# A fused two-block forward pass: the preparation of its chunked recurrence, put in another order

## The chip, the cores and the metric

The kernel runs on one core of one Trainium2 chip. The metric is the device time of one execution in microseconds (us), the median of several runs. Engines are named as the profile names them: PE is TensorE's matmuls and PEld its weight loads, DVE is VectorE, ACT is ScalarE, POOL is GpSimd, SP is SyncE.

## The reference, cut to what matters

Two transformer-like blocks run one after the other on 1024 tokens of width 1024. The first has sliding-window attention beside a recurrence (a time mix with a state per head), an output product, and a gated feed-forward stage. The second has three kinds of attention. The change lies in the preparation of the first block's recurrence:

```python
w_log = -softplus(-(w0 + tanh(zw) @ w_decay_up)) - 0.5
decay = exp(-exp(w_log))
a = sigmoid(a0 + za @ w_iclr_up)
g = sigmoid(zg) @ w_gate_up
kk = (k * k_k).reshape(B, S, H, N)
kk = kk / maximum(sqrt(sum(kk * kk, axis=-1, keepdims=True)), 1e-12)
k = k * (1.0 + (a - 1.0) * k_a)
def step(state, inp):                      # scanned over the 1024 tokens, 8 heads of 64
    sa = einsum('bhvk,bhk->bhv', state, -kk_t)
    state = state * w_t + sa * (kk_t * a_t) + v_t * k_t
    return state, einsum('bhvk,bhk->bhv', state, r_t)
```

Two elementwise products over all 1024 tokens are what the change cuts up: the mixed key k * (1 + (a - 1) k_a), and the scaled key kk * a.

## The kernel before, in words

Every engine has its own instruction stream, written out by hand, and semaphores order the streams. Channels lie on partitions: the 512 channels of the recurrence are four tiles of 128 partitions, m = 0 to 3, each 1024 tokens wide. On DVE and ACT the helper `InOrder` drains the engine between an operation and the next one, so their operations run strictly one after the other, and nearly all of them carry the helper's line, L152, in the trace.

**Preparation (L2613 to L2625 on DVE).** For each m, DVE runs a prefix scan into `cum`, the normalised key `kkn`, the mixed key (in place in `proj`) and the scaled key (in place in `kka`). ACT feeds it: `rates(m)` writes `ut` and `kka` (two sigmoids, event `lora_sig`), `key_mix(m)` writes `tt_` (event `lora_mix`). PE feeds both: `low_rank(m)` for the sigmoids and `spread` for the key norms (event `kinv_bc`, after `kkn_done` of the tile before). Before the last `spread`, PE runs `turned_masks()`, which transposes five level masks from `rmask` into PSUM bank 0; ACT copies these and their mirror images into `lmask` in ten operations (L1831 to L1838), between the sigmoid of `proj[:, 19, :]` and `key_mix(3)`. Then ACT loads the table for exponentials and computes `decays(0)`.

**Recurrence.** The tokens are 16 chunks of 64, and a software-pipelined loop runs over n from -4 on DVE and ACT and from -2 on PE, to 16. For chunk c, ACT writes the exponentials (`decays(c)`, event `ch_exp`), DVE multiplies them with keys and receptance (`prepare_a`, `prepare_b`, event `ch_prep`; `receptance_keys`), PE makes four pieces of products (`prep_piece(c, 0)` to `(c, 3)`, events `ch_mm`), DVE masks them (`m1`, two predicated copies into `xx`, event `ch_masked`, and `m2`), and ten `level_piece`s of PE, with copies by ACT (`y_copy`) and predicated copies by DVE (`level_in`, which reads `lmask`), invert a triangular matrix; four `state_piece`s carry the state. The order within round n is fixed on each engine. On DVE, round n = -3 prepares chunk 0 and clears `y_sb` and `st`; n = -2 masks chunk 0 and prepares chunk 1; n = -1 masks chunk 1, does the first two levels of chunk 0 and prepares chunk 2. DVE waits for `lmask_done` before n = -4, PE before n = -2. POOL writes identities into `xx` (L639), the first four as soon as `kkn_done` reaches 4.

Of the kernel before, what the change touches and what calls it, by code (L numbers as in the profile page):

```python
# [15 lines left out]
P = 128  # L16
# [146 lines left out]
def build(nc, dr, stop=99):  # L163
    with ExitStack() as ctx:
# [653 lines left out]
        def _(pe):  # L818
# [165 lines left out]
            def low_rank(m):  # L984

                if m:
                    pe.wait_ge(S("lora_sig"), m)
                for h in range(2):
                    t = slice(h * 512, (h + 1) * 512)
                    mm(ps[:, h, :], par("w_lora", m * P, P, 0, 64), proj[0:64, 18, t], start=True, stop=True)  # L990
                    last = mm(ps[:, 2 + h, :], par("w_lora", m * P, P, 64, P), proj[64:P, 18, t], start=True, stop=True)
                last.then_inc(S("lora_mm"), 1)

            def turned_masks():

                pe.wait_ge(S("lora_sig"), 4)
                pe.wait_ge(*landed("rmask_in"))
                for l in range(5):
                    for q in (slice(0, 64), slice(64, 128)):
                        last = mm(ps[q, 0, l * RC:(l + 1) * RC], rmask[q, (4 + l) * RC:(5 + l) * RC],  # L1000
                                  par("ident")[q, q], start=True, stop=True)
                last.then_inc(once("lmask_mm")[0], 1)

# [37 lines left out]
            low_rank(1)  # L1041
            values(NB - 1)
            for m in range(1, 4):
                if m == 3:
                    turned_masks()
                pe.wait_ge(S("kkn_done"), m)
                spread(sm["kinv"], m, 6).then_inc(S("kinv_bc"), 1)
                if m < 3:
                    low_rank(m + 1)


            pe.wait_ge(S("kkn_done"), 4)
# [106 lines left out]
                                      start=False, stop=True)  # L1159
                    last.then_inc(S("o_mm"), 1)  # L1160

            pe.wait_ge(*once("lmask_done"))
            for n in range(-2, N_CHUNK + 1):
                for k in range(5):
                    if 0 <= n - 1 and k < 4:
                        state_piece(n - 1, k)
                    if 0 <= n + 1 < N_CHUNK:
                        level_piece(n + 1, k)
                    if 0 <= n < N_CHUNK:
                        level_piece(n, k + 5)  # L1170
                    if n + 2 < N_CHUNK and k < 4:
                        prep_piece(n + 2, k)
# [507 lines left out]
        def _(eng):  # L1680
# [122 lines left out]

            rates(2)
            key_mix(2)
            rates(3)
            fn(proj[:, 19, :], proj[:, 19, :], ACT.Sigmoid).then_inc(S("lora_act"), 1)

            def decays(c):

# [17 lines left out]
            def late(n):  # L1828
                return 0 <= n < N_CHUNK

            act.wait_ge(*once("lmask_mm"))  # L1831
            for l in range(5):
                h = 2 << l
                for x, src in enumerate((lower(ps[:, 0, l * RC:(l + 1) * RC], h),
                                         upper(rmask[:, (4 + l) * RC:(5 + l) * RC], h))):
                    i_ = copy(lmask[:, l, x, :].rearrange("p (m n w) -> p m n w", m=4, w=h),
                              src.unsqueeze(1).to_broadcast([P, 4, HC // h, h]))
            i_.then_inc(once("lmask_done")[0], 1)  # L1838
            key_mix(3)
            eng.preload_act_table_set("natural_log_exp_and_others")  # L1840
            act.wait_ge(S("cum_done"), 4)
            for n in range(-4, N_CHUNK + 1):
                if n == -1:
                    act.wait_ge(S("st_upd"), 1)
                if n >= 1:
                    act.wait_ge(S("rhs_mm"), n)
                    copy(rhs[:, :, :], ps[:, 6, 0:256]).then_inc(S("rhs_cp"), 1)
                if early(n):
                    y_copy(n + 1, 0)
                if late(n):  # L1850
                    y_copy(n, 3)
                if 0 <= n + 2 < N_CHUNK:
                    act.wait_ge(S("ch_mm"), 4 * (n + 2) + 2)
                    act.wait_ge(S("ch_masked"), n + 3)
                    copy(b_tok[:, (n + 2) % 4, :, :], ps[:, 1, 256:]).then_inc(S("ch_btok"), 1)
                if early(n):
                    y_copy(n + 1, 1)
                if 0 <= n + 2 < N_CHUNK:
                    act.wait_ge(S("ch_mm"), 4 * (n + 2) + 3)
                    copy(vk_tok[:, (n + 2) % 4, :, :, :], ps[:, 2, :].rearrange("p (x m c) -> p x m c", x=2, m=4))\  # L1860
                        .then_inc(S("ch_tok"), 1)
                if n >= 1:
                    act.wait_ge(S("o_mm"), n)
                    copy(o1[:, :, (n - 1) * RC:n * RC], ps[:, 7, 0:256].rearrange("p (m t) -> p m t", t=RC))\
                        .then_inc(S("o_cp"), 1)
                if late(n):
                    y_copy(n, 4)
                if early(n):
                    y_copy(n + 1, 2)
                if n + 4 < N_CHUNK:  # L1870
                    decays(n + 4)


            act.wait_ge(S("st_upd"), N_CHUNK + 1)
# [608 lines left out]
        def _(eng):  # L2483
# [128 lines left out]
            ts(sm["kn"], sm["kn"], 1e-12, None, ALU.max)  # L2612
            reciprocal(sm["kinv"], sm["kn"]).then_inc(once("kinv")[0], 1)  # L2613
            memset(e_neg[:, :, :, 0:1], 1.0)
            dve.wait_ge(*landed("smask_in"))
            for m in range(4):
                dve.wait_ge(S("lora_sig"), m + 1)
                scan(cum[:, m, :], smask[:, :], ut[:, m % 2, :], 0.0, ALU.mult, ALU.add).then_inc(S("cum_done"), 1)
                dve.wait_ge(S("kinv_bc"), m + 1)
                stt(kkn[:, m, :], proj[:, 10 + m, :], par("k_k", m, 1), pair(6), ALU.mult, ALU.mult).then_inc(S("kkn_done"), 1)  # L2620
                dve.wait_ge(S("lora_mix"), m + 1)
                tt(proj[:, 10 + m, :], proj[:, 10 + m, :], tt_[:, m % 2, :], ALU.mult)
                dve.wait_ge(S("kkn_done"), m + 1)
                tt(kka[:, m, :], kka[:, m, :], kkn[:, m, :], ALU.mult)


            dve.wait_ge(*landed("rmask_in"))
# [39 lines left out]
            def late(n):  # L2667
                return 0 <= n < N_CHUNK

            dve.wait_ge(*once("lmask_done"))  # L2670
            for n in range(-4, N_CHUNK + 1):
                new = 0 <= n + 2 < N_CHUNK
                c = n + 2
                if late(n):
                    level_in(n, 2)
                if new:
                    dve.wait_ge(S("ch_mm"), 4 * c + 1)
                    tt(m1[:, c % 4, :, :], ps[:, 0, :].rearrange("p (m c) -> p m c", c=2 * RC), m_ar, ALU.mult)
                if n >= 1:
                    dve.wait_ge(S("u_mm"), n)  # L2680
                    vcopy(u_sb[:, :, :], ps[:, 6, 256:].rearrange("p (m c) -> p m c", c=RC)).then_inc(S("u_cp"), 1)
                if early(n):
                    level_in(n + 1, 0)
                if new:
                    dve.wait_ge(S("xx_id"), c + 1)
                    copy_pred(xx[:, c % 4, 1, :, 1::2], near(1), m1[:, c % 4, :, 1:RC:2])
                    dve.wait_ge(S("ch_mm"), 4 * c + 2)
                    copy_pred(xx[:, c % 4, 0, :, 0::2], near(0), ps[:, 1, 0:128].rearrange("p (m c) -> p m c", c=HC))\
                        .then_inc(S("ch_masked"), 1)
                if n >= 1:  # L2690
                    s = (n - 1) % 2
                    dve.wait_ge(S("ds_mm"), n)
                    tt(st[:, 1 - s, :, :], st[:, s, :, :], ps[:, 6, 0:256].rearrange("p (m c) -> p m c", c=RC), ALU.add)
                    tt(st[:, 1 - s, :, :], st[:, 1 - s, :, :], e_neg[:, (n - 1) % 5, :, RC:].to_broadcast([P, 4, RC]),
                       ALU.mult).then_inc(S("st_upd"), 1)
                if late(n):
                    level_in(n, 3)
                if 0 <= n + 3 < N_CHUNK:
                    prepare_a(n + 3)
                if early(n):  # L2700
                    level_in(n + 1, 1)
                if 0 <= n + 3 < N_CHUNK:
                    prepare_b(n + 3)
                if new:
                    dve.wait_ge(S("ch_mm"), 4 * c + 4)
                    tt(m2[:, c % 4, :, :], ps[:, 3, :].rearrange("p (m c) -> p m c", c=2 * RC), m_ar, ALU.mult)\
                        .then_inc(S("ch_m2"), 1)
                if late(n):
                    level_in(n, 4)
                if 0 <= n + 3 < N_CHUNK:  # L2710
                    receptance_keys(n + 3)
                if n == -3:
                    dve.wait_ge(S("att_out"), 16)
                    memset(y_sb[:, :, :, :], 0.0)
                    memset(st[:, 0, :, :], 0.0).then_inc(S("st_upd"), 1)
# [673 lines left out]
```

## Time and profile before

| | |
|---|---|
| Median of 3 runs | 2454.03 us (2453.65 to 2455.99) |
| Profiled execution | 2456.69 us, of which its span is 2454.9 us |
| PE busy | 2363.5 us, 96% of the span |
| DVE busy | 1389.8 us, 57% |
| ACT busy | 939.0 us, 38% |
| POOL busy | 1294.0 us, 53% |
| Mean granted clock of TensorE | 0.983 of full speed |

Busy shares are means over stages with different limits. All times below are counted from the start of the span. A granted clock of 1.00 is TensorE's upper level, 2.4 GHz, and 0.50 its lower one, 1.2 GHz.

### The profile page before, as it was taken

Reading aid. Unit: us, or ns where it says so; the run is one execution under the profiler, and the core shown is the slowest. Engines: PE = TensorE matmul, PEld = TensorE weight load, DVE = VectorE, ACT = ScalarE, POOL = GpSimd, SP = SyncE. Lnnn points to the kernel's source line nnn. Section 1 sums busy time; section 2 is a strip of 40 time slices with the busy share of each in tenths; the row PEclk is TensorE's granted clock in tenths of the full one; section 3 lists DMA queues with packets and bytes.
Section 4 is the critical chain, followed back from the end, with each engine's and each line's share of the span. In section 5 each row is a group of like instructions: output and inputs, shape, how many; then the busy total and the mean of one; then the engine's idle time right before and its main releaser. Section 6 shows DMA issues by size and latency. Waiting matters only on the chain.

```text
span 2454.9 us, 45626 instructions
## 1 busy us (share of the span) xinstructions
PE 2363.5 (96%) x17622; PEld 1881.5 (77%) x17622; DVE 1389.8 (57%) x1747; ACT 939.0 (38%) x1418; POOL 1294.0 (53%) x768
## 2 busy tenths in 40 slices
PE   7999979999999999999999999999999999998798
PEld 5777769996877788888888877887877777773367
DVE  4377685556257666666665434564454366655464
ACT  3133352222335444444444212232252135557641
POOL 3332100001666677777777789789676445530045
PEclk9999999999999999999999999999999999999999
DMA  4311000000432333333332655465321111122033
GB/s 146 80 37 34 27 16 4 5 4 19 146 113 94 120 111 111 108 115 116 110 107 92 234 199 189 168 209 186 130 92 62 45 48 48 53 73 86 1 118 122
DMA packets 106616, 231.79 MB, mean 94 GB/s; under 512 B 7368, under 2 KB 46664, under 8 KB 106312
## 3 DMA queue, kind: packets, MB, share of 16 engines
q1 hardware_dynamic: 82496, 169.89, 20.8%
q10 hardware_dynamic: 23944, 59.46, 7.5%
q8 instruction: 122, 2.00, 0.4%
q14 instruction: 54, 0.44, 0.1%
HBM read 190.52 MB, written 38.80 MB: 93 GB/s over the span
## 4 chain that ended last, share of the span: by engine, by line
PE 73%; DVE 9%; ACT 6%; POOL 5%; issue 3%; DMA 3%; ACTq 0%; DVEq 0%; POOLq 0%; SPq 0%
PE ps L834 11%; PE ps L1310 6%; PE ps L1311 6%; PE ps L1312 6%; PE ps L1467 6%; PE ps L930 5%; PE ps L1439 4%; PE ps L1490 3%; PE ps L1348 2%; PE ps L1350 2%; PE ps L1351 2%; DMA w_raw<-wall 2%; POOL w_lo L621 2%; ACT ab L152 2%; POOL w_hi L618 2%
## 5 line engine op out<-in xcount | busy, mean ns | idle before, releaser
L618 POOL TENSOR_TENSOR w_hi<-w_raw,small 128x1024 fp32r<-128x1024 f32 x156 | 305.9, 1961 | 738.4 <-PE ps L834 274.6
L621 POOL TENSOR_TENSOR w_lo<-w_raw,w_hi 128x1024 fp32r<-128x1024 f32 x156 | 431.2, 2764 | 12.3
L683 POOL TENSOR_TENSOR slot_lo<-scr,slot_hi 128x512 fp32r<-128x512 f32 x116 | 160.6, 1395 | 85.5 <-ACT slot_hi L152 85.5
L834 PE MATMUL ps<-x_hi,w_hi 128*128 128x512 f32 x448 | 176.0, 402 | 5.3 <-POOL w_lo L621 2.3
L834 PE MATMUL ps<-x_lo,w_hi 128*128 128x512 f32 x448 | 172.1, 393 | 0.0
L834 PE MATMUL ps<-x_hi,w_lo 128*128 128x512 f32 x448 | 172.0, 393 | 0.0
L152 ACT ACTIVATE slot_hi<-scr 128x512 fp32r<-128x512 f32 x116 | 73.4, 633 | 195.6 <-POOL scr L693 77.7
L1310 PE MATMUL ps<-t_hi,slot_hi 128*128 128x512 f32 x348 | 135.5, 389 | 0.4 <-ACT p L152 0.4
L1311 PE MATMUL ps<-t_lo,slot_hi 128*128 128x512 f32 x348 | 135.4, 389 | 0.0
L1312 PE MATMUL ps<-t_hi,slot_lo 128*128 128x512 f32 x348 | 135.4, 389 | 0.0
L639 POOL COPY xx<-rmask 128x512 f32<-128x512 f32 x16 | 11.8, 749 | 227.5 <-PE ps L1133 174.6
L152 DVE SCALAR_TENSOR_TENSOR cg<-ps,cst,cg 128x1023 f32<-128x1023 f32 (+1 forms) x60 | 76.9, 1282 | 68.2 <-ACT cg L152 62.5
L152 DVE TENSOR_TENSOR x_lo<-f_raw,x_hi 128x1024 fp32r<-128x1024 f32 x30 | 54.8, 1825 | 101.1 <-ACT x_hi L152 100.8
L152 DVE TENSOR_TENSOR f_lo<-f_raw,f_hi 128x1024 fp32r<-128x1024 f32 x32 | 61.7, 1928 | 81.4 <-ACT f_hi L152 81.3
L834 PEld LDWEIGHTS ps<-x_hi,w_hi 128*128 128x128 f32 x448 | 85.1, 190 | 29.1 <-POOL w_lo L621 5.8
L1348 PE MATMUL ps<-f_hi,w_hi 128*128 128x512 f32 x256 | 103.1, 403 | 0.3 <-DVE f_lo L152 0.3
L1351 PE MATMUL ps<-f_hi,w_lo 128*128 128x512 f32 x256 | 100.8, 394 | 0.0
L1350 PE MATMUL ps<-f_lo,w_hi 128*128 128x512 f32 x256 | 100.8, 394 | 0.0
L152 DVE TENSOR_TENSOR zz<-proj,e 128x256 f32<-128x256 f32 x112 | 72.8, 650 | 47.6 <-ACT e L152 35.4
L834 PEld LDWEIGHTS ps<-x_hi,w_lo 128*128 128x128 f32 x448 | 85.0, 190 | 18.5
L834 PEld LDWEIGHTS ps<-x_lo,w_hi 128*128 128x128 f32 x448 | 85.1, 190 | 16.9 <-issue 0.2
L1310 PE MATMUL ps<-x_hi,slot_hi 128*128 128x512 f32 x232 | 91.7, 395 | 5.7 <-DVE w L152 5.5
(389 smaller groups left out, 6471.9 us busy)
## 6 DMA issues: line engine op xcount, KB each, us to landing
w_raw<-wall SPq DMA_DIRECT2D x191, 512.0 KB, 3.5
f_raw<-f_spill SPq DMA_DIRECT2D x62, 512.0 KB, 4.5
f_spill<-cg SPq DMA_DIRECT2D x30, 512.0 KB, 3.4
v_raw<-wall SPq DMA_DIRECT2D x29, 512.0 KB, 3.5
ada_w<-wada ACTq DMA_DIRECT2D x24, 512.0 KB, 3.9
fill_spill<-stage ACTq DMA_DIRECT2D x24, 256.0 KB, 2.0
x_in<-xT ACTq DMA_DIRECT2D x8, 512.0 KB, 8.8
x<-xT ACTq DMA_DIRECT2D x8, 512.0 KB, 4.2
```

What stands on the lines that cost most here:

```text
L152: return emit(*args, **kw)
L618: nc.gpsimd.tensor_tensor(w_hi[:, u, :, :], w_raw[:, u, :, :], sm["one"].unsqueeze(2).to_broadcast([P, KT, P]), ALU.mult).then_inc(S("w_hi ...
L621: nc.gpsimd.tensor_tensor(w_lo[:, u, :, :], w_raw[:, u, :, :], w_hi[:, u, :, :].bitcast(F32), ALU.subtract).then_inc(S("w_split"), 1)
L683: tt_p(slot_lo[i][:, :, :], src, slot_hi[i][:, :, :].bitcast(F32), ALU.subtract).then_inc(later("s_lo")[0], 1)
L834: last = mm(ps[:, 2 * u + h, :], w[:, u, k, :], x[:, k, h * 512:(h + 1) * 512], start=(k == 0 and w is w_hi and x is hi), stop=(k == KT - ...
L1310: mm(up_bank(q, b), w1[:, k, :], hi[:, k, :], start=(fresh and k == 0), stop=False, skip_group_check=True)
L1311: mm(up_bank(q, b), w1[:, k, :], lo[:, k, :], start=False, stop=False, skip_group_check=True)
L1312: last = mm(up_bank(q, b), w2[:, k, :], hi[:, k, :], start=False, stop=(k == 3), skip_group_check=True)
L1348: mm(down_bank(dg, d), w_hi[:, u, 2 * d + k, :], hi[:, k, :], start=(j == 0 and k == 0), stop=False, skip_group_check=True)
L1350: mm(down_bank(dg, d), w_hi[:, u, 2 * d + k, :], lo[:, k, :], start=False, stop=False, skip_group_check=True)
L1351: last = mm(down_bank(dg, d), w_lo[:, u, 2 * d + k, :], hi[:, k, :], start=False, stop=(j == N_STEP - 1 and k == 1), skip_group_check=True)
L1467: last = mm(ps[:, 7, :], w[:, g % 2, k, :], x[:, k, h * 512:(h + 1) * 512], start=(k == 0 and w is w_hi and x is x_hi), stop=(k == KT - 1 ...
```

## The change

On PE, `turned_masks` moves behind the last `spread` and writes PSUM bank 5 instead of bank 0; the wait for `lmask_done` moves from ahead of n = -2 to n = -1. On ACT, the sigmoid of `proj[:, 19, :]` moves ahead of `rates(3)`, `key_mix(3)` follows `rates(3)` directly, and the ten mask copies move behind `decays(1)`. On DVE, the mixed keys of m = 2, 3 and the scaled keys of all m are computed for the first four chunks (256 tokens) ahead of the loop; the other 768 tokens follow at the end of round n = -3 (two mixed keys, ahead of the clearing of `y_sb` and `st`) and of round n = -2 (four scaled keys). DVE's wait for `lmask_done` moves to n = -1.

```diff
@@ PE, turned_masks
-                        last = mm(ps[q, 0, l * RC:(l + 1) * RC], rmask[q, (4 + l) * RC:(5 + l) * RC],
+                        last = mm(ps[q, 5, l * RC:(l + 1) * RC], rmask[q, (4 + l) * RC:(5 + l) * RC],
@@ PE, before the loop
             for m in range(1, 4):
-                if m == 3:
-                    turned_masks()
                 pe.wait_ge(S("kkn_done"), m)
                 spread(sm["kinv"], m, 6).then_inc(S("kinv_bc"), 1)
                 if m < 3:
                     low_rank(m + 1)
+            turned_masks()
@@ PE, the loop
-            pe.wait_ge(*once("lmask_done"))
             for n in range(-2, N_CHUNK + 1):
+                if n == -1:
+                    pe.wait_ge(*once("lmask_done"))
@@ ACT, before the loop
             key_mix(2)
+            fn(proj[:, 19, :], proj[:, 19, :], ACT.Sigmoid).then_inc(S("lora_act"), 1)
             rates(3)
-            fn(proj[:, 19, :], proj[:, 19, :], ACT.Sigmoid).then_inc(S("lora_act"), 1)
+            key_mix(3)
...
-            act.wait_ge(*once("lmask_mm"))
-            for l in range(5):
-                h = 2 << l
-                for x, src in enumerate((lower(ps[:, 0, l * RC:(l + 1) * RC], h),
-                                         upper(rmask[:, (4 + l) * RC:(5 + l) * RC], h))):
-                    i_ = copy(lmask[:, l, x, :].rearrange("p (m n w) -> p m n w", m=4, w=h),
-                              src.unsqueeze(1).to_broadcast([P, 4, HC // h, h]))
-            i_.then_inc(once("lmask_done")[0], 1)
-            key_mix(3)
+            def level_masks():
+
+                act.wait_ge(*once("lmask_mm"))
+                for l in range(5):
+                    h = 2 << l
+                    for x, src in enumerate((lower(ps[:, 5, l * RC:(l + 1) * RC], h),
+                                             upper(rmask[:, (4 + l) * RC:(5 + l) * RC], h))):
+                        i_ = copy(lmask[:, l, x, :].rearrange("p (m n w) -> p m n w", m=4, w=h),
+                                  src.unsqueeze(1).to_broadcast([P, 4, HC // h, h]))
+                i_.then_inc(once("lmask_done")[0], 1)
+
             eng.preload_act_table_set("natural_log_exp_and_others")
@@ ACT, the loop
                 if n + 4 < N_CHUNK:
                     decays(n + 4)
+                if n == -3:
+                    level_masks()
@@ DVE, before the loop
+            NEAR = 4 * RC
+            far = slice(NEAR, T)
+            def mixed(m, t):
+                tt(proj[:, 10 + m, t], proj[:, 10 + m, t], tt_[:, m % 2, t], ALU.mult)
+            def scaled_keys(m, t):
+                tt(kka[:, m, t], kka[:, m, t], kkn[:, m, t], ALU.mult)
-                tt(proj[:, 10 + m, :], proj[:, 10 + m, :], tt_[:, m % 2, :], ALU.mult)
+                mixed(m, slice(0, T if m < 2 else NEAR))
-                tt(kka[:, m, :], kka[:, m, :], kkn[:, m, :], ALU.mult)
+                scaled_keys(m, slice(0, NEAR))
@@ DVE, the loop
-            dve.wait_ge(*once("lmask_done"))
             for n in range(-4, N_CHUNK + 1):
+                if n == -1:
+                    dve.wait_ge(*once("lmask_done"))
...
                 if 0 <= n + 3 < N_CHUNK:
                     receptance_keys(n + 3)
+                if n == -3:
+                    for m in (2, 3):
+                        mixed(m, far)
+                if n == -2:
+                    for m in range(4):
+                        scaled_keys(m, far)
                 if n == -3:
                     dve.wait_ge(S("att_out"), 16)
                     memset(y_sb[:, :, :, :], 0.0)
```

## Rows read from the trace of the kernel before

**Rows 1.** The chain that ended last, 300 to 372 us: start, length, what.

```profile
334.35 1.24 ACT tt__81 L152
...
338.97 0.57 DVE ar L152
...
352.25 0.66 PE ps L1107 x16
```

**Rows 2.** Timeline of DVE ahead of the loop: start, length, ..., [idle before, releaser].

```profile
309.11 0.69 DVE L152 TENSOR_TENSOR proj<-raw 128x511 f32<-128x511 f32 x1
...
317.19 1.23 DVE L152 TENSOR_TENSOR kka<-kka,kkn 128x1024 f32<-128x1024 f32 x1
319.12 2.29 DVE L152 TENSOR_TENSOR_SCAN cum<-smask,ut 128x1024 f32<-128x1024 f32 x1 [0.70 <-ACT kka L152]
...
331.83 2.29 DVE L152 TENSOR_TENSOR_SCAN cum<-smask,ut 128x1024 f32<-128x1024 f32 x1
334.22 1.28 DVE L152 SCALAR_TENSOR_TENSOR kkn<-proj,cst,ps 128x1024 f32<-128x1024 f32 x1
335.62 1.62 DVE L152 TENSOR_TENSOR proj<-proj,tt__81 128x1024 f32<-128x1024 f32 x1
337.32 1.48 DVE L152 TENSOR_TENSOR kka<-kka,kkn 128x1024 f32<-128x1024 f32 x1
```

**Rows 3.** The same view, DVE in the loop's first rounds.

```profile
338.97 0.57 DVE L152 SCALAR_TENSOR_TENSOR ar<-kkn,e_neg 128x256 f32<-128x256 f32 x1 [0.18 <-ACT e_pos L152]
...
341.38 0.42 DVE L152 TENSOR_TENSOR proj<-proj 128x256 f32<-128x256 f32 x1
...
343.44 0.69 DVE L152 TENSOR_TENSOR m<-ps,rmask 128x512 f32<-128x512 f32 x1 [0.51 <-PE ps L1064]
...
344.97 0.45 DVE L152 COPY_PREDICATED xx<-rmask,ps 128x128 f32<-128x128 uint32 x1 [0.32 <-PE ps L1073]
345.52 0.43 DVE L152 SCALAR_TENSOR_TENSOR ar<-kkn,e_neg 128x256 f32<-128x256 f32 x1
...
348.82 0.69 DVE L152 TENSOR_TENSOR m<-ps,rmask 128x512 f32<-128x512 f32 x1
349.58 0.72 DVE L152 COPY_PREDICATED xx<-lmask,ps 128x256 f32<-128x256 uint32 x1
```

**Rows 4.** Timeline of ACT, 324 to 346 us.

```profile
324.81 1.24 ACT L152 ACTIVATE tt__81<-kka,small,cst 128x1024 f32<-128x1024 f32 x1
...
327.19 1.11 ACT L152 ACTIVATE ut<-ps,cst 128x1024 f32<-128x1024 f32 x1 [1.15 <-PE ps L991]
328.38 1.11 ACT L152 ACTIVATE kka<-ps,cst 128x1024 f32<-128x1024 f32 x1
329.57 1.06 ACT L152 ACTIVATE proj<-proj 128x1024 f32<-128x1024 f32 x1
330.71 0.28 ACT L152 ACTIVATE lmask<-ps 128x128 f32<-128x128 f32 x1
...
345.51 0.38 ACT L152 ACTIVATE b_tok<-ps 128x256 f32<-128x256 f32 x1 [6.67 <-DVE xx L152]
```

**Rows 5.** Timelines of POOL and PE, 322 to 348 us.

```profile
335.56 4.46 POOL L639 COPY xx<-rmask 128x512 f32<-128x512 f32 x4 [52.88 <-DVE kkn L152]
...
330.42 3.21 PE L1009 MATMUL ps<-cst,small 128*64 128x128 f32 x32
341.44 1.97 PE L1064 MATMUL ps<-ar,b_ch 64*64 64x128 f32 x16 [7.81 <-DVE k_ch L152]
...
347.50 1.09 PE L1064 MATMUL ps<-ar,b_ch 64*64 64x128 f32 x16 [0.32 <-DVE k_ch L152]
```

**Rows 6.** Windows: stretch, length, busy time of PE, PEld, DVE, ACT, POOL, clock, DMA.

```profile
344.00:344.50 0.50, 0.50 (x14) 0.50 (x14) 0.43 (x2) 0.00 (x0) 0.00 (x0) 0.50 0.00 0
...
345.00:345.50 0.50, 0.50 (x24) 0.50 (x22) 0.42 (x1) 0.00 (x0) 0.00 (x0) 1.00 0.00 0
...
353.00:367.00 14.00, 14.00 (x442) 13.98 (x440) 9.12 (x19) 5.00 (x14) 0.00 (x0) 1.00 0.01 4
```

## The prediction

> **What bounds the kernel now.** I read the chain of waits first. After the attention it runs through ACT and DVE, from the loop's first preparation through DVE, and from 352.25 us on it is PE's without a break for the whole recurrence [rows 1]. The windows agree: from 353 us PE is busy 14.00 of 14.00 us at a granted clock of 1.00 [rows 6]. What happens before 352 us can therefore do one thing to the end: set when PE's unbroken stretch starts. Whatever that start shifts by, the end should shift by, since later stages wait for the recurrence's results.
>
> Next I asked which engine sets that start. The chain names ACT, whose sigmoid, ten mask copies, `key_mix(3)` and table load follow each other without idle time from 328.38 us [rows 4]. But the chain names only the last wait. DVE's timeline shows that DVE was as late: from the scan at 319.12 us to the first operation of the loop at 338.97 us every row follows the one before, and the only idle time worth naming is 0.18 us [rows 2, 3]. Up to the mask product of chunk 1 at 348.82 us there are two more waits for PE, 0.51 and 0.32 us [rows 3]. So **two engines bound the preparation together**, and relieving ACT alone gives nothing; what counts is how DVE's row of work up to 348.82 us grows or shrinks.
>
> That product is the mark I follow. Behind it come the first `level_in` of chunk 0 at 349.58 us [rows 3], the level piece of PE that reads it, a copy by ACT, and PE's stretch from 352.25 us [rows 1]: 3.43 us from mark to stretch, all of it ordered behind the mark.
>
> **The change part by part.** *Mask copies, ACT.* They leave ACT's path to the first exponentials (from 330.71 us, ten, up to `key_mix(3)` at 334.35 us: 3.6 us [rows 1, 4]). In the new place they come behind `decays(1)`, at about 334.5 us, and end near 338.1 us; ACT's next work, `b_tok` of chunk 0, waited 6.67 us for DVE [rows 4] and starts after 343 us in the new order too. Cost nothing; without that cover, at most 3.6 us.
>
> *The sigmoid, ACT.* It fills the 1.15 us in which ACT waited for PE's `low_rank(3)` [rows 4], but takes 1.06 us after `key_mix(2)` ends at 326.05 us, so the rmask transfer (issued by ACT just ahead of `ut`) and the rates of m = 3 start about 0.4 us later. The second sigmoid ends at 329.9 us instead of 329.49 us, and the last scan waits for it.
>
> *Turned masks, PE.* The last `spread` no longer waits for rmask's transfer and the transposes. It ended at 333.63 us [rows 5], would start at 328.5 us now and is ready long before `kkn` of m = 3. This is needed: with the scan 1.9 us earlier, the old end would hold `kkn`. The mask's bank 5 is first used by chunk 1's levels, behind PE's new wait. Both moved waits for `lmask_done` stand at about 343 us (PE) and 350 us (DVE), where the masks have been done since 338 us: free.
>
> *Near and far products, DVE.* A 256-wide product took 0.42 us [rows 3], 511-wide 0.69 us, 1024-wide 1.23 us [rows 2]. No 768-wide one is in the trace; its price lies between 0.69 and 1.23 us, and I take 0.96 us, on the straight line through the three rows. From one operation's end to the next one's start pass about 0.075 us. Then:
> - Scaled key of m = 0: 0.81 us less before the scan of m = 1. DVE already waited 0.70 us there for ACT [rows 2], so this only lengthens the wait. Its far part is then work added behind that wait: 0.96 + 0.075 = 1.04 us (0.77 to 1.31).
> - The other five cut products (mixed m = 2, 3; scaled m = 1, 2, 3) each cost 0.42 + 0.96 + 0.075 - 1.23 = 0.225 us more in two parts than in one: 1.13 us (-0.2 to 2.5).
> - New waits: the scan of m = 2 starts at about 324.76 us, 0.1 us after DVE is free; that of m = 3 at 329.94 us, 0.4 us after: 0.5 us.
> - Given back: 0.10 of the 0.18 us, and the excess over the usual gap in the two waits for PE, 0.43 and 0.24 us, because the far products of round -3 run while PE makes chunk 0's pieces: 0.77 us. Also 0.1 us, if POOL's four identity copies, which lie beside DVE's last products (1.62 and 1.48 us where 1.23 us is usual [rows 2, 5]), start at 333.7 us and meet shorter ones.
>
> The schedule that follows: scan of m = 3 at 329.9 us (331.83 before [rows 2]), its `kkn` at 332.3 us, the near products up to 334.9 us, chunk 0's preparation at 335.1 us instead of 338.97 us, that is **3.9 us earlier**. PE starts chunk 0's pieces at 337.6 us. But DVE then does two far products (2.1 us) before its clearing and chunk 0's masks, which come at 341.5 us (343.44 before [rows 3]), chunk 1's preparation from 343.4 us, and four far products (4.1 us) before the mark. The mark comes at 348.82 + 1.04 + 1.13 + 0.5 - 0.87 = **350.6 us, 1.8 us later** (bounds 0.2 to 3.4). The early start is given back within two rounds, because the far products were put ahead of the mark and not behind it, where DVE is idle 5 of 14 us [rows 6].
>
> *TensorE's clock.* Today PE is idle 7.81 us before chunk 0's first piece, which then takes 1.97 us; the same piece of chunk 1 takes 1.09 us after 0.32 us of idle [rows 5]. The granted clock was 0.50 (1.2 GHz) up to 344.5 us, 3.1 us after PE began, and 1.00 (2.4 GHz) from 345 us [rows 6]. In the new order PE has done all it can of chunks 0 and 1 by about 348 us and waits for the mark's `level_in`, done at 352.1 us: about 4 us idle right ahead of its unbroken stretch. If the clock falls there, up to 3.1 us of work run at half speed, 1.55 us lost at most; as part falls on PE's own wait for ACT and the rise may come sooner, I take 0.9 us (0 to 1.6). The Trainium skill ("TensorE: Matmul & The Clock Gate", "What's actually happening") says that "the default state is throttled, and activity releases the throttle"; that speaks against a change that puts an idle hole ahead of dense work. By that rule the 0.9 us is due, and without it the sum would be 1.8 us alone; no row here shows a hole of 4 us, so it stays open.
>
> **Sum.** 1.8 + 0.9 = 2.7 us later: 2456.69 + 2.7 = 2459.4 us for the profiled execution. That one lay 2.7 us above the median of the runs, 2454.03 us, so the median should come to **2456.7 us** (bounds 0.2 to 5.0 us: 2454.2 to 2459.0). A measurement of this kernel can tell about 0.2%, 4.9 us, from no change, so this is no difference that can be told.
>
> **The rivals.** *One: ACT's chain alone was the bound.* Then the 3.9 us by which chunk 0 starts earlier reach PE's stretch: 2450.1 us. For it speaks that the chain of waits names ACT; against it, that DVE has no idle time to give up in those rows, and that six far products stand in order ahead of the mark. Even so it would be 0.16%. To pass 0.2% PE would have to gain a further 1 us of clock.
>
> *Two: the lower clock lasts.* PE's work from 337.6 to 352 us comes in small pieces with holes, so TensorE may enter the loop at 1.2 GHz and hold it through round 0, 14 us of dense work [rows 6]. Half of that is 7 us on top of 1.8 us: 2462.8 us, slower by 0.36%. It decides from about 6 us of dense work at the lower level on. Against it: after the 7.81 us hole the clock came back after 3.1 us.
>
> *Three: no loss at the clock.* The hole is too short to lower it: 2455.8 us.
>
> *Four: the change doesn't separate what it means to separate.* If the reordering moved ACT's work but DVE's order were held by ACT as before, nothing would move: 2454.0 us. The scan of m = 3 cannot start earlier than ACT's sigmoid, 0.4 us later than now, yet 1.9 us ahead of its old start, so I give this little.
>
> **How the numbers follow.** The forecast gets 0.55, rival one 0.13, two 0.11, three 0.16, four 0.05. The range takes in the forecast's bounds with 1 us on each side for the spread of runs (2.3 us between the three), rivals three and four, and reaches towards rival one: 2451.2 to 2460.2 us; it leaves out rival two and most of rival one. Faster by over 0.2% (below 2449.1 us) holds only the fast part of rival one: 0.05. Slower (above 2458.9 us) holds rival two and the upper end of the forecast: 0.16. Within 0.2%: 0.79.
>
> **What would show it.** Right: `kka` of m = 3 on ACT ends near 329.9 us; POOL's identities start near 333.7 us; chunk 0's first piece on PE starts near 337.6 us; 768-wide products take about 0.96 us; the mark comes near 350.6 us with no idle time on DVE ahead of it; PE has a hole of about 4 us before 352 us and a granted clock of 0.50 behind it; each round after that is as long as before. Wrong: a mark earlier than 348.8 us, far products well off 0.96 us, no hole on PE, or rounds of another length, which would mean that the start of PE's stretch doesn't set the end.

## The result and the profile after

The changed kernel takes **2459.84 us** (median of 20 runs, 2451.72 to 2464.47), the kernel before 2453.84 us in the same comparison (20 runs, 2444.73 to 2458.40). The ratio is **1.0024**, 95% interval 1.0016 to 1.0032: slower by 5.9 us (3.9 to 7.9). The forecast was 2456.7 us, 2.7 us slower (bounds 0.2 to 5.0 us), with a range up to 2460.2 us. The direction held. The size forecast was half of what came, and the median lies inside the range only by the 1 us that was added to the upper bound, 2459.0 us, for the spread of runs.

The profiled execution of the changed kernel took 2451.72 us (span 2449.9 us), 8 us under the median, so totals of single profiles can't be compared. Stretches can. The scan of m = 1 starts at 314.81 us here and at 319.12 us before [rows 2], although nothing ahead of it that matters to its start was changed; so everything below is counted from that scan.

DVE's timeline after (start, length, operation, [idle time before, releaser]), ahead of the loop and in its first rounds:

```profile
312.88 0.43 DVE L152 TENSOR_TENSOR kka<-kka,kkn 128x256 f32<-128x256 f32 x1
314.81 2.29 DVE L152 TENSOR_TENSOR_SCAN cum<-smask,ut 128x1024 f32<-128x1024 f32 x1 [1.50 <-ACT kka L152]
...
325.66 2.29 DVE L152 TENSOR_TENSOR_SCAN cum<-smask,ut 128x1024 f32<-128x1024 f32 x1 [0.53 <-ACT kka L152]
328.04 1.28 DVE L152 SCALAR_TENSOR_TENSOR kkn<-proj,cst,ps 128x1024 f32<-128x1024 f32 x1
329.42 0.86 DVE L152 TENSOR_TENSOR proj<-proj,tt__81 128x256 f32<-128x256 f32 x1
330.35 0.68 DVE L152 TENSOR_TENSOR kka<-kka,kkn 128x256 f32<-128x256 f32 x1
331.18 0.60 DVE L152 SCALAR_TENSOR_TENSOR ar<-kkn,e_neg 128x256 f32<-128x256 f32 x1 [0.15 <-issue]
...
334.11 1.99 DVE L152 TENSOR_TENSOR proj<-proj,tt__81 128x768 f32<-128x768 f32 x2
...
337.32 0.69 DVE L152 TENSOR_TENSOR m<-ps,rmask 128x512 f32<-128x512 f32 x1
...
342.45 4.06 DVE L152 TENSOR_TENSOR kka<-kka,kkn 128x768 f32<-128x768 f32 x4
346.65 0.69 DVE L152 TENSOR_TENSOR m<-ps,rmask 128x512 f32<-128x512 f32 x1
...
352.72 0.43 DVE L152 COPY_PREDICATED xx<-lmask,ps 128x256 f32<-128x256 uint32 x1 [2.51 <-PE ps L1109]
```

The reader is to see three things. Chunk 0's preparation starts 16.37 us after the scan (331.18 - 314.81), 19.85 us before [rows 2, 3]: 3.5 us earlier. The mark, chunk 1's mask product, starts 31.84 us after it, 29.70 us before: 2.1 us **later**, with six far products ahead of it and no idle time right before it. And behind the mark DVE waits 2.51 us for PE, where it waited 1.04 us before. The rows of the kernel before for this wait, for PE's first piece of chunk 2 and for the first product behind the recurrence:

```profile
353.42 0.43 DVE L152 COPY_PREDICATED xx<-lmask,ps 128x256 f32<-128x256 uint32 x1 [1.04 <-PE ps L1110]
...
356.04 1.07 PE L1064 MATMUL ps<-ar,b_ch 64*64 64x128 f32 x16
...
569.49 3.70 PE L1181 MATMUL ps<-proj,cst 128*128 128x512 f32 x8 [0.48 <-ACT proj L152]
```

PE's timeline after, in the same columns:

```profile
333.67 1.97 PE L1063 MATMUL ps<-ar,b_ch 64*64 64x128 f32 x16 [6.80 <-DVE k_ch L152]
...
341.13 1.09 PE L1063 MATMUL ps<-ar,b_ch 64*64 64x128 f32 x16 [1.28 <-DVE k_ch L152]
...
343.42 0.66 PE L1072 MATMUL ps<-cst,b_ch 64*64 64x64 f32 x16
348.19 1.06 PE L1099 MATMUL ps<-xx,m 64*64 64x32 f32 x16 [4.11 <-DVE xx L152]
349.07 1.10 PE L1078 MATMUL ps<-cst,proj 64*64 64x64 f32 x16
...
352.48 1.95 PE L1086 MATMUL ps<-ar,k_ch 64*64 64x128 f32 x16
...
356.25 1.07 PE L1063 MATMUL ps<-ar,b_ch 64*64 64x128 f32 x16
...
569.85 3.70 PE L1181 MATMUL ps<-proj,cst 128*128 128x512 f32 x8 [0.48 <-ACT proj L152]
```

Windows of the hole, of the work behind it, and of what follows (stretch, length, busy time of PE, PEld, DVE, ACT, POOL, then the granted clock and DMA):

```profile
344.25:348.00 3.75, 0.00 (x0) 0.00 (x0) 3.38 (x5) 0.00 (x0) 0.00 (x0) 0.95 0.00 0
348.25:354.00 5.75, 5.75 (x94) 5.75 (x96) 2.55 (x6) 1.26 (x3) 0.00 (x0) 0.50 0.00 0
354.50:360.00 5.50, 5.50 (x178) 5.48 (x176) 3.73 (x8) 1.68 (x5) 0.00 (x0) 1.00 0.02 6
```

PE is idle for 4.11 us while DVE makes the four far scaled keys. Its dense work behind the hole runs 5.75 of 5.75 us at 0.50 (1.2 GHz), 94 records, where the next 5.50 us hold 178 at 1.00. A mean of 0.95 over the 3.75 us up to 348.00 us, with two levels, puts the fall at 347.6 us. Chunk 2's first piece on PE starts 41.44 us after the scan (356.25 - 314.81), 4.52 us later than before (36.92 us in the timeline there; the expectations below count by the chain of waits, where a piece starts when the one ahead of it ends, 0.17 us later in both). From that piece to the first product behind the recurrence pass 213.6 us after and 213.45 us before. So between these two profiles 4.5 us of loss arise in these 41 us, **2.1 us on DVE and 2.4 us at TensorE's clock**, and the recurrence hands them on whole. The kernel before doesn't repeat as well as the changed one, though: two kernels below, "delay2" and "delay4", have its code up to there, and against all three profiles of that code the three of the changed kernel are 3.3 to 4.5 us late.

### The profile page after: what moved, and what is told of

Its sections match the earlier page's. It is cut to its first block, busy times and chain, and to the rows that moved or that the text cites. A ratio compares the mean times of both kernels' runs of the same rounds, so it can differ in the third digit from the quotient of the medians.

```text
span 2449.9 us, 45640 instructions
## 1 busy us (share of the span) xinstructions
PE 2357.5 (96%) x17622; PEld 1877.4 (77%) x17622; DVE 1392.0 (57%) x1753; ACT 939.0 (38%) x1418; POOL 1291.6 (53%) x768
## 4 chain that ended last, share of the span: by engine, by line
PE 80%; DVE 9%; ACT 6%; POOL 3%; issue 2%; DMA 1%; DVEq 0%; ACTq 0%; POOLq 0%; SPq 0%
PE ps L834 11%; PE ps L1310 6%; PE ps L1312 6%; PE ps L1311 6%; PE ps L1467 6%; PE ps L930 5%; PE ps L1348 5%; PE ps L1350 4%; PE ps L1351 4%; PE ps L1439 4%; PE ps L1490 3%; ACT ab L152 2%; PE ps L1109 2%; PE ps L1099 1%; PE ps L879 1%
## 5 line engine op out<-in xcount | busy, mean ns | idle before, releaser
L639 POOL COPY xx<-rmask 128x512 f32<-128x512 f32 x16 | 10.2, 649 | 233.8 <-PE ps L1132 182.8
```

## The experiments

All readings in one table. "Mark" and "chunk 2" count from the scan of m = 1; "rest" is from the first product behind the recurrence (in delay2 and delay4: behind the added products) to the end of the span; the last column is the ratio to the kernel before, as it ran in the same comparison, with its 95% interval.

| kernel | mark | chunk 2 | rest | median, us | ratio |
|---|---|---|---|---|---|
| before | 29.70 | 36.92 | 1885.4 | 2453.84 | |
| changed | 31.84 | 41.44 | 1880.1 | 2459.84 | 1.0024 (1.0016 to 1.0032) |
| again | 31.84 | 41.20 | 1888.6 | 2461.89 | 1.0033 (1.0020 to 1.0047) |
| again2 | 31.87 | 41.37 | 1888.8 | 2458.82 | 1.0020 (1.0007 to 1.0034) |
| uncut | 29.92 | 37.15 | 1885.4 | 2453.19 | 1.0001 (0.9988 to 1.0013) |
| awake | 31.85 | 39.07 | 1879.5 | 2455.48 | 1.0009 (0.9996 to 1.0021) |
| by_chunk | 27.70 | 34.93 | 1887.9 | 2453.02 | 0.9999 (0.9985 to 1.0012) |
| by_chunk2 | 26.24 | 33.47 | 1889.3 | 2452.92 | 0.9990 (0.9978 to 1.0003) |
| by_chunk2_b | 26.23 | 33.46 | 1883.0 | 2452.74 | 0.9993 (0.9981 to 1.0004) |
| cut_only | 33.99 | 42.59 | 1883.4 | 2456.40 | 1.0004 (0.9989 to 1.0020) |
| cut_only_b | 33.90 | 42.18 | 1883.6 | 2458.82 | 1.0016 (1.0003 to 1.0029) |
| delay2 | 29.83 | 37.06 | 1883.3 | 2453.90 | 1.0004 (0.9992 to 1.0016) |
| delay4 | 30.55 | 37.91 | 1883.9 | 2456.13 | 1.0007 (0.9998 to 1.0016) |

The two distances also give the clock's price by their difference: from mark to chunk 2 pass 7.2 to 7.4 us in the eight profiles without a low clock behind the mark, 9.4 to 9.6 us in the three of the changed kernel, 8.3 and 8.6 us in the two of DVE's cut alone.

**The changed kernel again.**

> The changed kernel itself, as the anchor for the others on the same chip. Two distances are read in every run, both from the start of the scan of m = 1 on DVE: to the mark (mask product of chunk 1 on DVE; 29.70 us in the profile before, 31.84 us after) and to PE's first piece of chunk 2 (37.09 us before, 41.61 us after). Theory (DVE's far products ahead of the mark, then a lower clock behind PE's hole): mark again at 31.8 us within 0.2, because DVE's rows are fixed; chunk 2's first piece between 39.5 and 42 us, because the clock's fall and rise need not lie the same way each time; the whole 4 to 6 us slower than before. Rival (the loss arises later, in stages the change doesn't touch): chunk 2's first piece no later than 38 us, or rounds longer than 13.9 us, and the same loss in total.

Both distances came as the theory has them: 31.84 and 41.20 us. By the median the loss was larger this time, 8.1 us (4.9 to 11.5). That left up to 4 us unexplained, which is taken up below.

**Is ACT's chain the bound?** (uncut)

> Only PE's and ACT's part of the change: masks behind decays(1), key_mix(3) and the sigmoid moved, bank 5, the waits for lmask_done moved; DVE's products stay whole and ahead of the loop. Theory (DVE and ACT bound the preparation together): DVE has nothing to give up but 0.1 us, mark at 29.6 us, chunk 2's first piece at 37.0 us, the time within 1 us of the kernel before. Rival (ACT's chain alone was the bound): chunk 0 prepared up to 3.9 us earlier, mark near 26 us, about 3.9 us faster than before.

```diff
-                mixed(m, slice(0, T if m < 2 else NEAR))
+                mixed(m, slice(0, T))
-                scaled_keys(m, slice(0, NEAR))
+                scaled_keys(m, slice(0, T))
...
-                if n == -3:
-                    for m in (2, 3):
-                        mixed(m, far)
-                if n == -2:
-                    for m in range(4):
-                        scaled_keys(m, far)
```

DVE's timeline of this kernel, the loop's first operation and the mark:

```profile
339.05 0.59 DVE L152 SCALAR_TENSOR_TENSOR ar<-kkn,e_neg 128x256 f32<-128x256 f32 x1 [0.15 <-issue]
...
349.15 0.69 DVE L152 TENSOR_TENSOR m<-ps,rmask 128x512 f32<-128x512 f32 x1
```

The masks are out of ACT's path, and the first operation of the loop starts 19.82 us after the scan, as before (19.85). Nobody releases it any more ("issue"): DVE simply isn't free sooner. The idle time ahead of it is 0.15 us, where it was 0.18 us with ACT named [rows 3], so ACT's share of it was 0.03 us at most. The mark comes at 29.92 us (29.6 expected). Ratio 1.0001. ACT's chain alone was not the bound, and rival one falls.

**What does the hole cost?** (awake; four useless products on PE, extra work)

> The changed kernel with four products of 512 columns by PE put into its hole ahead of the levels of chunk 0 (into bank 7, which nobody reads; extra work, nothing left out). About 0.9 us each, 3.6 us in a hole of 4.1 us. Theory (the lower clock behind the hole costs 2.4 us): mark stays at 31.8 us, the granted clock stays 1.00 from 342 us on, chunk 2's first piece at 39.2 us instead of 41.6, and the time falls by about 2.4 us against the changed kernel, so that 2.1 us over the kernel before are left. Rival (the clock is not what costs): chunk 2's first piece stays at 41.6 us or comes later, and the time does not fall.

```diff
                 for k in range(5):
+                    if n == -1 and k == 2:
+                        for _ in range(4):
+                            mm(ps[:, 7, :], par("center"), par("w_gate"), start=True, stop=True)
```

PE's timeline (the four products are eight records), and a window of the work behind them, as long as the one behind the hole above:

```profile
347.02 3.70 PE L1167 MATMUL ps<-cst 128*128 128x512 f32 x8
351.20 0.66 PE L1099 MATMUL ps<-xx,m 64*64 64x32 f32 x16 [0.48 <-DVE xx L152]
351.69 0.66 PE L1078 MATMUL ps<-cst,proj 64*64 64x64 f32 x16
...
353.09 0.66 PE L1106 MATMUL ps<-y_sb,xx 64*64 64x32 f32 x16 [0.28 <-ACT y_sb L152]
```

```profile
351.25:357.00 5.75, 5.47 (x162) 5.32 (x164) 3.77 (x9) 2.43 (x7) 0.00 (x0) 1.00 0.02 4
```

The first level piece takes 0.66 us instead of 1.06 us, the clock stays at 1.00, 162 records lie in 5.75 us instead of 94, the mark is where it was, and chunk 2 starts at 39.07 us: **2.37 us earlier with more work**. By the trace the clock term is shown. The median lies 2.2 us over the kernel before (-1.0 to 5.2), where 2.1 us were expected. Against the changed kernel in the same comparison ("again", 8.1 us over) that is 5.9 us less, more than the trace's 2.4 us; the two intervals are wide enough for either.

**Is it the products' place?** (by_chunk)

> The changed kernel, but the far scaled keys are not made at the end of round -2; each of rounds 0 to 11 makes those of the chunk that the next round prepares (one 256-wide product, 0.42 us and 0.075 us of gap). Theory (their place ahead of the mark is the loss): mark at 31.84 - 4.14 = 27.7 us, no hole on PE, no lower clock behind it, chunk 2's first piece at about 35.1 us; the 0.5 us per round lie in DVE's idle 5 of 14 us, so the time is 2.0 us under the kernel before and 6.5 to 8 us under the changed one. Rival (the products cost wherever they stand): twelve times 0.5 us hold PE in its unbroken stretch, rounds of 14.4 us instead of 13.9, the time 4 us over the kernel before.

```diff
-                if n == -2:
-                    for m in range(4):
-                        scaled_keys(m, far)
+                if 0 <= n and n + 4 < N_CHUNK:
+                    t = slice((n + 4) * RC, (n + 5) * RC)
+                    tt(kka[:, :, t], kka[:, :, t], kkn[:, :, t], ALU.mult)
```

DVE's timeline, the mark, and one of the products that now stand in the rounds:

```profile
342.27 0.69 DVE L152 TENSOR_TENSOR m<-ps,rmask 128x512 f32<-128x512 f32 x1
...
359.41 0.42 DVE L152 TENSOR_TENSOR kka<-kka,kkn 128x256 f32<-128x256 f32 x1
360.79 0.43 DVE L152 COPY_PREDICATED xx<-lmask,ps 128x256 f32<-128x256 uint32 x1 [0.96 <-PE ps L1109]
```

The same wait of DVE for PE in the changed kernel:

```profile
367.55 0.43 DVE L152 COPY_PREDICATED xx<-lmask,ps 128x256 f32<-128x256 uint32 x1 [1.46 <-PE ps L1109]
```

Mark at 27.70 us and chunk 2 at 34.93 us, as expected to a tenth: 2.0 us ahead of the kernel before. The product in the round takes its 0.5 us out of a wait for PE that was 1.46 us long and is 0.96 us now. From chunk 2's first piece to the first product behind the recurrence pass 213.74 us, 0.3 us more than in the kernel before for all twelve products together, so the rival falls. The median is between 8 and 9 us under the changed kernel's in the same comparison (6.5 to 8 expected), but level with the kernel before (0.9999), not 2 us under it; the interval (-3.7 to 2.9 us) holds both.

**More of DVE's row taken away.** (by_chunk2, and by_chunk2_b once more)

> The scaled keys chunk by chunk as in the run before, and two more steps of DVE's row ahead of the mark cut: the far mixed key of m = 3 moves from round -3 into round -1, where DVE waited 1.04 us for the second level of chunk 0, and the sigmoid of proj[:, 19, :] goes behind key_mix(3), so that the rates of m = 3 start 0.4 us earlier. Theory (DVE's row up to the mark sets the start of PE's stretch): mark 1.4 us earlier than with the scaled keys alone, at 26.3 us from the scan of m = 1; chunk 2's first piece at 33.5 to 33.7 us (34.93 before); about 3 us under the kernel before. Rival (PE's pieces of chunk 0 at the lower clock are now the bound, and the far product in round -1 holds the second level): mark at 27 us or later, chunk 2's first piece no earlier than 34.5 us.

```diff
-            fn(proj[:, 19, :], proj[:, 19, :], ACT.Sigmoid).then_inc(S("lora_act"), 1)
             rates(3)
             key_mix(3)
+            fn(proj[:, 19, :], proj[:, 19, :], ACT.Sigmoid).then_inc(S("lora_act"), 1)
...
+                if n == -1:
+                    mixed(3, far)
...
-                    for m in (2, 3):
-                        mixed(m, far)
+                    mixed(2, far)
```

```profile
344.12 0.69 DVE L152 TENSOR_TENSOR m<-ps,rmask 128x512 f32<-128x512 f32 x1
...
347.76 0.96 DVE L152 TENSOR_TENSOR proj<-proj,tt__81 128x768 f32<-128x768 f32 x1
348.79 0.43 DVE L152 COPY_PREDICATED xx<-lmask,ps 128x256 f32<-128x256 uint32 x1
```

The far product of m = 3 fits exactly into the old wait of 1.04 us (the `level_in` behind it waits for nobody), the mark comes at 26.24 us and chunk 2 at 33.47 us, 3.45 us ahead of the kernel before.

> The version with scaled keys by chunk, one far mixed key in round -1 and the sigmoid behind key_mix(3), again, to narrow its interval: chunk 2's first piece came 3.45 us earlier than in the kernel before. Theory: 33.5 us again, and the median 2 to 4 us under the kernel before. Rival (the later stages take it back): no difference.

The same distances again (26.23, 33.46). The medians lie 0.7 and 0.9 us under the kernel before's; the ratios, 0.9990 and 0.9993, each have 1 inside their interval. Faster than the changed kernel: yes. Faster than the kernel before: likely by the trace, not shown by the medians.

**DVE's cut alone.** (cut_only, and cut_only_b once more; PE and ACT as in the kernel before)

> Only DVE's part of the change: PE and ACT as in the kernel before (masks ahead of key_mix(3) and the table load). Theory (two engines bound together, and the far products stand ahead of the mark): chunk 0's preparation starts when ACT's exponentials are there, 19.8 us from the scan of m = 1 as before; from there the far products follow in full, mark at 35.3 us (29.70 before, 31.84 with the whole change), chunk 2's first piece at 44 to 45.5 us, about 5.5 us by DVE and 1 to 3 us by the clock, that is 6.5 to 8.5 us over the kernel before. Rival (the cut alone is harmless and ACT's order is what costs): mark at 31.8 us, time near that of the kernel before.

```profile
329.42 1.28 DVE L152 SCALAR_TENSOR_TENSOR kkn<-proj,cst,ps 128x1024 f32<-128x1024 f32 x1 [1.86 <-PE ps L1009]
331.45 0.75 DVE L152 TENSOR_TENSOR proj<-proj,tt__81 128x256 f32<-128x256 f32 x1 [0.75 <-ACT tt__81 L152]
332.28 0.67 DVE L152 TENSOR_TENSOR kka<-kka,kkn 128x256 f32<-128x256 f32 x1
333.80 0.43 DVE L152 SCALAR_TENSOR_TENSOR ar<-kkn,e_neg 128x256 f32<-128x256 f32 x1 [0.85 <-ACT e_pos L152]
...
348.86 0.69 DVE L152 TENSOR_TENSOR m<-ps,rmask 128x512 f32<-128x512 f32 x1
```

The mark came at 33.99 us, not 35.3. My expectation took the old start of chunk 0's preparation, 19.85 us, as ACT's time. These rows show ACT's time by itself, since DVE now waits for it twice, and once for PE (1.86 us, for the last `spread`, which here still stands behind the turned masks): 18.93 us (333.80 - 314.87). In the kernel before DVE was the later of the two **by about 0.9 us**, although the chain of waits named ACT. ACT's own row there agrees: its exponentials for chunk 0 were done at 337.86 us, while DVE was busy with `kka` until 338.80 us [rows 2].

```profile
337.44 0.42 ACT L152 ACTIVATE e_pos<-cum 128x256 f32<-128x256 f32 x1
```

The rival falls as well: PE's and ACT's new order, which alone moves nothing ("uncut"), brings the mark 2.1 us forward once DVE's row is cut (31.84 us against 33.99 us). Chunk 2 came 5.7 us later than before (5.3 us in the other profile), against an expected 7 to 8.4.

> DVE's part of the change alone, again, since its first median lay only 1.0 us over the kernel before although chunk 2's first piece came 5.7 us later. Theory (the first median was scatter of the later stages): the same 42.6 us to chunk 2's first piece, and a median 3 to 7 us over the kernel before. Rival (the later stages give 4 us back at this shift): about 1 us over it again.

The second median is 3.9 us over the kernel before (0.7 to 7.1), the first was 1.0 us (-2.7 to 4.9).

**Where do the medians' other microseconds come from?**

> The changed kernel once more, for the part of the loss that the two distances don't show: up to chunk 2's first piece it was 4.3 and 4.5 us late in the two profiles, while the whole was 6.0 and 8.6 us slower by the medians. Theory (the loss ends with that piece): the same two distances (31.8 and 41.2 to 41.5 us), 213.6 us from chunk 2's first piece to the first product behind the recurrence as in every profile so far, and a median 3.5 to 6 us over the kernel before. Rival (a further 2 us are lost in later stages): again 6 us or more.

31.87 and 41.37 us again, and 4.9 us by the median (1.7 to 8.3). So the three comparisons of the changed kernel give 5.9, 8.1 and 4.9 us, weighted by their runs 6.2 us, and the three intervals put together come to about 4.6 to 7.8 us. The trace's 3.3 to 4.5 us lie just below that: probably some 2 us are lost where the two distances don't show them.

> The kernel before with two useless products of 512 columns on PE (0.91 us each) between the recurrence and the first product behind it: everything up to there is unchanged, all later work starts 1.8 us later. It asks how the rest of the program takes a pure shift, since in nine profiles the part behind the recurrence took between 1879.5 and 1889.3 us. Theory (a shift passes through unchanged on the mean): 1.8 us over the kernel before. Rival (the later stages answer to when they start, through TensorE's clock): a change that differs from 1.8 us by 3 us or more in either direction.

> The same with four products, 3.6 us. Theory: 3.6 us over the kernel before. Rival: a change that differs from 3.6 us by 3 us or more in either direction.

```diff
+            for _ in range(2):
+                mm(ps[:, 7, :], par("center"), par("w_gate"), start=True, stop=True)
             centered(0)
```

The ratios give 1.0 us (-2.0 to 3.9) for a shift of 1.8 us and 1.7 us (-0.5 to 3.9) for 3.6 us. Both intervals hold the plain shift, and neither shows a rule by which later stages answer to their start; they are too wide to tell a shift from a little less. What the profiles do show is how far the later stages scatter in one and the same program. The stretch from 1400 to 1600 us, first in the changed kernel's first profile, then in "again":

```profile
1400.00:1600.00 200.00, 199.64 (x912) 162.52 (x911) 90.18 (x66) 47.36 (x53) 169.81 (x68) 0.99 0.58 199
```

```profile
1400.00:1600.00 200.00, 200.00 (x877) 162.93 (x877) 85.62 (x63) 43.62 (x49) 168.25 (x66) 0.96 0.56 189
```

Same program, PE busy throughout in both, clock 0.99 against 0.96 and 912 against 877 records of PE; from the recurrence to the end 1880.1 against 1888.6 us. That is nearly twice what this change does to its own stretch. The start of the scan of m = 1 scatters too, from 314.6 to 319.4 us in the thirteen profiles.

## Why the prediction came out as it did

**What held.** Relieving ACT alone gave nothing (uncut, 1.0001), and DVE's cut alone ran into ACT and PE (cut_only). "Bound together" has to be read with the size, though: DVE's row ended 0.9 us after ACT's, so before the change DVE alone was the bound. Chunk 0's preparation started 3.5 us earlier (3.9 us forecast); the far products stand ahead of the mark and gave that back within two rounds. 768-wide products took 0.96 us, as interpolated. The sigmoid held the last scan: DVE waited 0.53 us there and 0.16 us at the scan of m = 2, together 0.54 us over the usual gap (0.5 us forecast). The masks on ACT were free, with `b_tok` waiting another 5.19 us behind them. POOL's copies began right behind `kkn` of m = 3. The two waits for PE disappeared (the mask product at 337.32 us has no idle time ahead of it). The shift reached the end of the recurrence undiminished.

POOL's and ACT's timelines after:

```profile
329.39 2.86 POOL L639 COPY xx<-rmask 128x512 f32<-128x512 f32 x4 [51.02 <-DVE kkn L152]
...
339.14 0.38 ACT L152 ACTIVATE b_tok<-ps 128x256 f32<-128x256 f32 x1 [5.19 <-DVE xx L152]
```

**DVE's term, 1.8 us forecast, 2.1 us measured.** About half of the difference is POOL's neighbourhood. I gave 0.1 us back because POOL's identity copies would meet shorter products. The two near products beside them took 0.86 and 0.68 us where 0.42 us is usual, 0.70 us more; the two whole products before had lost 0.64 us there (1.62 and 1.48 us against 1.23 us [rows 2]), so nothing came back. Chunk 0's first two products took 0.60 and 0.67 us, as long as before. Of the rest, about 0.1 us is the idle time ahead of chunk 0's preparation: 0.15 us of it stayed, where I had given back 0.10 of the 0.18 us. What is left are small gaps. The only gain was POOL's: its four copies took 2.86 us against 4.46 us before [rows 5]. In "cut_only" they ended at 333.43 us, before chunk 0's first product (333.80 us), which took its usual 0.43 us:

```profile
330.77 2.66 POOL L639 COPY xx<-rmask 128x512 f32<-128x512 f32 x4 [52.32 <-DVE kkn L152]
```

**The clock's term, 0.9 us forecast (0 to 1.6), 2.4 us measured: outside its bounds.** The failed step is the reading of [rows 6]. From "1.00 again 3.1 us after PE began" I made "at most 3.1 us of work at half speed". Three more windows of the kernel before tell the rest:

```profile
337.50:338.00 0.50, 0.00 (x0) 0.00 (x0) 0.50 (x1) 0.42 (x2) 0.50 (x2) 0.78 0.00 0
...
338.00:344.25 6.25, 2.81 (x37) 2.84 (x39) 4.80 (x10) 0.77 (x2) 2.02 (x2) 0.50 0.00 1
...
344.50:345.00 0.50, 0.50 (x21) 0.50 (x19) 0.18 (x2) 0.00 (x0) 0.00 (x0) 0.90 0.00 0
```

The low stretch had lasted from 337.8 to 344.6 us, 6.8 us, and PE happened to begin 3.7 us into it. After the change it is as long, from 347.6 us to 354.4 us, and PE begins 0.6 us into it: 6.2 us of dense work at the lower level. They cost 2.4 us and not the half, 3.1 us: pieces that start 0.49 us after one another in "awake" (351.20, 351.69) start 0.88 us after one another here (348.19, 349.07), which is less than double, and PE's wait for ACT's copy, 0.28 us in "awake", is gone. The windows of the kernel before would have allowed for 6.8 us of low clock, not for 3.1 us. Even the 6.8 us are no bound: in "delay4", with the same code up to there, the low stretch lasted from 336.4 to 346.7 us, 10.2 us, and PE worked in it for 6.5 us; in the second profile of DVE's cut alone it lasted 3.4 us behind the hole.

```profile
336.00:336.50 0.50, 0.00 (x0) 0.00 (x0) 0.43 (x2) 0.43 (x2) 0.50 (x2) 0.94 0.00 0
336.50:346.50 10.00, 6.29 (x92) 6.32 (x94) 7.63 (x15) 2.13 (x6) 2.29 (x2) 0.50 0.01 2
346.50:347.00 0.50, 0.50 (x14) 0.50 (x11) 0.00 (x0) 0.43 (x2) 0.00 (x0) 0.82 0.00 0
```

In the changed kernel 4.11 us of idle ended at 0.50, and with the same hole filled ("awake") the clock stayed at 1.00. The Trainium skill's rule ("TensorE: Matmul & The Clock Gate", "What's actually happening"), that activity releases the throttle, agrees with these traces.

**The sum and the rivals.** 1.8 + 0.9 = 2.7 us against 2.1 + 2.4 = 4.5 us in the first two profiles (3.3 to 4.5 us over all of them) and 5.9 us (3.9 to 7.9) by the medians. The rest of 1.4 us or more is open: the first comparison's interval holds 4.5 us, but the three together lie above it, and no row shows a place for it. The sum's bounds, 0.2 to 5.0 us, hold the trace's figure and not the median's. That the median came to lie in the range all the same is luck: the clock's term was too small by more than its bounds, and the medians lie above even the trace's sum.

Rival one fell with "uncut", three with the low clock, four with the preparation 3.5 us earlier. Rival two was to decide from about 6 us of dense work at the lower level on, and 6.2 us came; what it had too large was the reach, a round of 14 us, and so the price, 7 us where 2.4 us were measured. The outcome lies between the forecast and rival two. The ratio, 1.0024, is just over the 0.2% that I called the limit of what can be told, so it lies in the case to which I gave 0.16.

## What to carry to other kernels

When two engines end a stage together, count the row of work of both up to the first event that starts the long stretch; the chain names only the last wait, and here it named the engine that was 0.9 us earlier. Work that is put off gains only if it lands behind that event, in waits that the trace shows: the four far scaled keys cost 4.1 us ahead of the mark (31.84 against 27.70 us) and 0.3 us at most in the waits behind it. A hole opened on TensorE just before dense work can't be priced by how soon the clock came back after work began last time: the same hole of 4.11 us cost between 1.1 and 2.4 us in five profiles (from mark to chunk 2, over the usual 7.2 us), and low stretches between 3.4 and 10.2 us long stood in the windows.

## What the runs showed that I had not expected

- The kernel before pays for the clock too, and not always the same: with code that is identical up to there, "delay4" has the mark at 30.55 us and chunk 2 at 37.91 us, "before" at 29.70 and 36.92 us; the low clock lasts until 346.7 us there, and DVE waits another 0.70 us for a piece of chunk 0.
- PE's hole of 4.11 us was followed by the lower clock in all five profiles that have it, but not from the same place on: in the second one of DVE's cut alone the first piece behind the hole still took 0.68 us and the clock, 0.66 over the 5 us from 353.50 us, fell behind it (chunk 2 at 42.18 instead of 42.59 us). The 1.28 us of idle in the changed kernel were not followed by it: the piece behind them, like the one in [rows 5], took 1.09 us.
- Beside POOL's copies a 256-wide product of DVE took up to 0.86 us instead of 0.42 us. The Trainium skill ("GPSIMD Engine Reference", "1. Specifications") names the SBUF interfaces as shared between VectorE and GpSimd, contended by VectorE instructions with two SBUF inputs. These products have two, and the trace agrees as far as it goes: the long ones are those beside the copies, but no run moved POOL's copies alone.
- The part behind the recurrence took from 1879.5 to 1889.3 us without any change to it, with the granted clock of 1400 to 1600 us between 0.96 and 0.99. Medians of 11 or 12 runs resolve about 3 us here. The distances within the trace repeat to 0.1 us on DVE and 0.4 us on PE in the kernels that ran again, but the three profiles with the code of the kernel before up to chunk 2 (before, delay2, delay4) differ by 0.85 and 1.0 us.
